# Even layer's row sums added up on GpSimd, and one attention tile's norm and scores moved ahead of an output projection

**Profile.** One profiled execution on the slowest core, in us unless ns is written; L12 is line 12 of the kernel. 1 busy time (PEld: TensorE's weight loads), 2 busy tenths in 40 slices (PEclk: granted clock), 3 DMA queues, 4 the chain that ended last, 5 costly groups with the idle time before them and its releaser, 6 DMA issues.

```text
span 3331.1 us, 49947 instructions; the slowest of 8 cores (3307.4 to 3331.1 us)
## 1 busy us (share of the span) xinstructions
PE 3129.2 (94%) x17206; PEld 1519.2 (46%) x17206; DVE 1394.6 (42%) x2458; ACT 1174.9 (35%) x2292; POOL 413.6 (12%) x392
## 2 busy tenths in 40 slices
PE   5999999799999999999998677999999999999998
PEld 1655555344444444444444444444444444444443
DVE  2444445466322434454213877565422233222222
ACT  2656555455212211211223454545322223222311
POOL 4111011000100000000002431100001011110100
PEclk9999999899999999999999888999999999999999
DMA  9676668485621122224015767786621011101100
GB/s 193 131 167 153 149 167 224 114 197 165 153 70 38 39 76 70 66 75 113 35 39 158 169 142 148 139 207 166 169 47 51 1 51 51 51 1 51 51 26 26
DMA packets 198531, 344.60 MB, mean 103 GB/s; under 512 B 100752, under 2 KB 131728, under 8 KB 192400
## 3 DMA queue, kind: packets, MB, share of 16 engines
q1 hardware_dynamic: 168112, 248.55, 24.4%
q0 software_dynamic: 30176, 92.86, 16.0%
HBM read 269.52 MB, written 115.89 MB: 116 GB/s over the span
## 4 chain that ended last, share of the span: by engine, by line
PE 82%; DMA 8%; ACT 3%; SPq 3%; DVE 2%; issue 2%; POOL 0%; ACTq 0%; DVEq 0%; POOLq 0%
PE ps L688 76%; SPq L353 2%; PE ps L825 2%; DMA wkT<-ca_wk 2%; DMA wvT<-ca_wv 2%; DMA xA<-x 1%; ACT sq L1059 1%; PE ps L657 1%; DMA xA<-scr_res 1%; DMA xB<-scr_res 1%; PE ps L742 1%; PE ps L881 1%; DMA scr_res<-xB 1%; DMA gy<-gys 1%; DVE xn L1374 1%
## 5 line engine op out<-in xcount | busy, mean ns | idle before, releaser
L688 PE MATMUL ps<-xn,wgu 128*128 128x512 bf16 x5632 | 1229.4, 380 | 3.2 <-DVE xn L1374 2.6
L688 PEld LDWEIGHTS ps<-xn,wgu 128*128 128x128 bf16 x5632 | 551.5, 98 | 671.3 <-issue 12.0
L1285 ACT ACTIVATE scr<-ps 128x512 f32<-128x512 f32 x352 | 210.2, 597 | 1348.8 <-PE ps L688 1313.2
L688 PE MATMUL ps<-hid,wdn 128*128 128x512 bf16 x2816 | 612.7, 380 | 2.1 <-DVE u L1850 2.1
L1765 DVE TENSOR_TENSOR hid<-scr,ps 128x512 bf16<-128x512 f32 x352 | 241.6, 688 | 851.1 <-PE ps L688 561.0
L688 PEld LDWEIGHTS ps<-hid,wdn 128*128 128x128 bf16 x2816 | 275.8, 98 | 335.7 <-issue 5.0
L688 PE MATMUL ps<-xn,l_wi 128*128 128x512 bf16 x1024 | 235.2, 387 | 8.8 <-DVE xn L1374 4.5
L688 PE MATMUL ps<-cpt,cvw 128*128 128x512 bf16 x1024 | 233.6, 388 | 5.7 <-ACT cpt L1259 5.7
L1388 DVE TENSOR_TENSOR xB<-xB,ps 128x512 f32<-128x512 f32 x152 | 103.0, 687 | 322.1 <-PE ps L688 320.1
L688 PE MATMUL ps<-cm,xn 128*128 128x512 bf16 x1024 | 223.8, 379 | 0.0
L680 POOL TENSOR_TENSOR rstd<-sq 128x512 f32<-128x512 bf16 x23 | 26.5, 1154 | 1463.0 <-ACT sq L1059 1463.0
(11 more groups left out here) (267 smaller groups left out, 2771.9 us busy)
## 6 DMA issues: line engine op xcount, KB each, us to landing
xA<-scr_res SPq DMA_DIRECT2D x100, 512.0 KB, 6.5
scr_res<-xB SPq DMA_DIRECT2D x60, 512.0 KB, 3.6
xB<-scr_res SPq DMA_DIRECT2D x60, 512.0 KB, 6.7
scr_res<-xA SPq DMA_DIRECT2D x48, 512.0 KB, 3.2
wgu<-ffn_gu POOLq DMA_DIRECT2D x22, 1024.0 KB, 12.5
xA<-x SPq DMA_DIRECT2D x32, 512.0 KB, 14.3
xB<-xp SPq DMA_DIRECT2D x32, 512.0 KB, 9.4
scr_res<-xC POOLq DMA_DIRECT2D x32, 512.0 KB, 9.2
```

What stands on the lines that cost most here:

```text
L688: i = pe.matmul(pb, lhs(k), rhs(k), start=k == 0, stop=k == n - 1)
L1285: a.activation(self.scr[:, hc % 2, :], self.bank_of(("ga", li, u, hc)), AF.Silu).then_inc(A.up(("ev", "ga", li, u, hc)))
```

**Starting point.**

| what | value |
|---|---|
| time, median of 3 runs (lowest, highest) | 3320.28 us (3317.45, 3802.24) |
| profiled execution, its own time | 3332.74 us |
| its span on the slowest core; all cores | 3331.1 us; 3307.4 to 3331.1 us |
| granted TensorE clock, mean of each core | 0.976 to 0.980 |
| busy: TensorE, VectorE, ScalarE, GpSimd | 94%, 42%, 35%, 12% |
| chain that ended last: TensorE, DMA, ScalarE | 82%, 8%, 3% |
| one square on ScalarE (line 1059), mean of 256 | 622 ns |

**Reference program.**

```python
for i in range(DEPTH):                       # DEPTH 2: layer 0 even, layer 1 odd
    if i % 2 == 0:
        hn = rmsnorm(x, e_norm[j])
        a_u, a_v, b_a, b_g = split(hn @ e_w_in[j])          # 1024 -> 4 x 512
        out_a = gmlp_spatial_gate(gelu(a_u), gelu(a_v), ...) # layernorm, 128-position mix
        out_b = conformer_conv(b_a, b_g, ...)                # GLU, causal conv(31), layernorm, silu
        mix = concatenate([out_a, out_b]) @ e_w_out[j]
    else:
        ...                                  # state-space layer
    x = x + mix
    x = x + cross_attention(rmsnorm(x, ca_norm[i]), rmsnorm(mem, ca_mem_norm[i]), wq, wk, wv, wo)
    x = x + swiglu(rmsnorm(x, ffn_norm[i]), wg, wu, wd)
return rmsnorm(x, final_norm)
```

**Patch.** The seven even-layer norms after the first, and the first norm of C0, are added to `PRE`: GpSimd adds up their squares, right after `fill`, and TensorE does one multiplication for each where it did eight. That multiplication now stands behind the output projection of the tile before (in tile 0 behind the first fold), ahead of `fold_mvw`. ScalarE's order stays: squares, then the evictions of the last projections (`aug`), then the norm. At the end of the pass the sums, the norm and the scores of C0's tile 1 stand ahead of the last even output projection instead of inside and behind it, with the turns of tile 0.

```diff
--- before.py
+++ after.py
@@ -33,7 +33,7 @@
         NORMS.append(("F1", _u + 1))
 BEFORE = {k: (NORMS[n - 1] if n else None) for n, k in enumerate(NORMS)}
 
-PRE = [(ps, i) for ps in ("F0", "F1") for i in range(1, NT)] + [("L1", i) for i in range(NT)] + [("FN", i) for i in range(NT)]
+PRE = [("L0", i) for i in range(1, NT)] + [("C0", 0)] + [(ps, i) for ps in ("F0", "F1") for i in range(1, NT)] + [("L1", i) for i in range(NT)] + [("FN", i) for i in range(NT)]
 ZT_AT = [(4, 12), (4, 16)] + [(5, hc) for hc in range(1, 18, 3)]
 GAIN = {"L0": G_E, "C0": G_CA, "F0": G_FFN, "L1": G_O, "C1": G_CA + 8, "F1": G_FFN + 8, "FN": G_FIN}
 PASS_BEFORE = {"C0": "L0", "F0": "C0", "L1": "F0", "C1": "L1", "F1": "C1"}
@@ -517,6 +517,7 @@
 
             g.wait_ge(self.hsh_in.s, self.hsh_in[i])
             g.tensor_copy(self.hsh[:, :, 0:8, 1:4], self.hsh[:, :, 32:40, 0:3]).then_inc(G.up(("fill", i)))
+            self.pool_presum(g, ("L0", i + 1) if i + 1 < NT else ("C0", 0))
             for k in range(4):
                 g.wait_ge(A.s, A["ev", "cv", i, k])
                 g.tensor_copy(self.y16[:, 4 * k:4 * k + 4, :], self.ysh[:, 4 * k:4 * k + 4, :]).then_inc(G.up(("y16", i, k)))
@@ -701,6 +702,8 @@
         self.pe_lnsums(pe, NT - 1)
         for b in range(1, 4):
             self.pe_scores(pe, 0, 0, b)
+        self.pe_sums(pe, ("C0", 1), range(8))
+        self.pe_ahead(pe, 0, 0)
         self.pe_even_out(pe, NT - 1)
         for u in range(NT):
             self.pe_cross(pe, 0, u)
@@ -806,12 +809,13 @@
             pe.wait_ge(self.wi_in[3].s, self.wi_in[3]["all"])
         for fc in range(4):
             self.group(pe, ("au", i, fc), "a", lambda dc: self.l0_wi[:, 3, dc, fc * 128:(fc + 1) * 128], lambda dc: xn[:, dc, :], 8)
-        self.pe_sums(pe, ("L0", i + 1) if i + 1 < NT else ("C0", 0), range(8))
         if i > 0:
             self.pe_even_out(pe, i - 1)
-            self.pe_fold_mvw(pe, i)
         else:
             self.pe_fold_kv(pe, i)
+        self.pe_presum(pe, ("L0", i + 1) if i + 1 < NT else ("C0", 0))
+        if i > 0:
+            self.pe_fold_mvw(pe, i)
         pe.wait_ge(self.hsh_in.s, self.hsh_in[i])
         pe.wait_ge(G.s, G["fill", i])
         hs = self.hsh[:].rearrange("p b n t -> p b (n t)")
@@ -855,8 +859,6 @@
         pe.wait_ge(V.s, V["ga", i, 3])
         pe.wait_ge(self.bs_in.s, self.bs_in[i])
         for dc in range(8):
-            if i == NT - 1 and dc == 3:
-                self.pe_sums(pe, ("C0", 1), range(8))
             self.group(pe, ("eo", i, dc), "v", lambda k: self.l0_wo[:, k, dc * 128:(dc + 1) * 128],
                        lambda k: self.ga[:, k, :] if k < 4 else self.bs[:, k - 4, :], 8)
 
@@ -898,7 +900,7 @@
     def pe_cross(self, pe, li, u):
         P, A = self.P, self.A
         cvw, cpt = self.ca[li][1], self.ca[li][4]
-        if (li, u) != (1, 0):
+        if u > 0:
             self.pe_ahead(pe, li, u)
         nxt = self.cross_next(li, u) if (li, u) != (1, 0) else None
         late = u + 1 == NT
@@ -1267,9 +1269,11 @@
         nxt = self.cross_next(li, u)
         for b in range(4):
             if u + 1 < NT:
-                if b == 3 and nxt is not None:
+                if b == 3 and nxt is not None and u > 0:
                     self.act_squares(a, nxt, range(4))
                 self.act_exp(a, li, u + 1, b)
+        if nxt is not None and u == 0:
+            self.act_squares(a, nxt, range(4))
         if nxt is not None:
             self.act_squares(a, nxt, range(4, 8) if u + 1 < NT else range(8))
             self.act_rstd(a, nxt)
@@ -1403,9 +1407,9 @@
             self.dve_max(v, 0, 0, b)
             self.dve_weights(v, 0, 0, b - 1)
         self.dve_weights(v, 0, 0, 3)
+        self.dve_norm(v, ("C0", 1), ("s", 0, 0, 3, 1))
+        self.dve_softmax(v, 0, 1)
         for dc in range(8):
-            if dc == 4:
-                self.dve_norm(v, ("C0", 1), ("s", 0, 0, 3, 1))
             self.dve_resid(v, "L0", NT - 1, dc, ("eo", NT - 1, dc))
         for u in range(NT):
             self.dve_cross(v, 0, u)
@@ -1746,7 +1750,7 @@
         self.dve_weights(v, li, u, 3)
 
     def dve_cross(self, v, li, u):
-        if u + 1 < NT and (li, u) != (1, 0):
+        if 0 < u < NT - 1:
             self.dve_softmax(v, li, u + 1)
         nxt = self.cross_next(li, u)
         for dc in range(8):
```

**Estimate beforehand.** The prediction took TensorE to set the pace in the even pass. Its terms, 43 + 15.5 + 8 - 1 = 65 us more than before, gave 3385 us, range 3360 to 3404.

**Effect.** Change in run time: +2.4%.

The changed kernel is slower: ratio to before 1.0235, 95% interval 1.0212 to 1.0259, so about 3399 us for 3321.45. The forecast was 3385 us with a range of 3360 to 3404. In some runs of this 8-core program one die runs at a lower granted clock: the plain median of the six timed runs (3505.37 us) contains three such runs and the ratio leaves them out, but it counts one of 3416.01 us with a die at 0.96, beside the two in which both dies kept 0.97, which took 3383.96 and 3388.82 us, 1.020 times the mean of the four comparable runs of before (3319.3 us). The profiled execution's own time is 3383.96 us, its span 3382.3 us on core 0; the spans of all cores lie between 3362.1 and 3382.3 us, and the clocks between 0.967 and 0.972.

What follows compares the result with a forecast made beforehand.

Steps and rivals of the forecast that it cites:

- Removing seven of eight steps of the norm's sum: Even pass, steady tile: one of eight sum steps stays on TensorE, removing about 2.9 us of work and waiting per tile.
- The wait ahead of the projection's fifth group: Even pass, output projection: TensorE idles 8.2 us until late evictions free banks for groups 4 to 7.
- From the fill copy to the fifth group: Even pass: DMA wait ahead of the fill copy lasts until 416.85; the first needed eviction comes at 422.5.
- The lower granted clock after the wait: Even pass, projection's second half: four matmuls take 1.86 us instead of 1.02 after idling, adding 1.8 us.
- Six steady tiles: Even pass: 5.4 us later projection end plus 1.8 us for the clock in each tile, 43 us in all.
- The last tile: End of even pass: fill comes behind the whole projection; second half starts about 14 us later, plus 1.5 for the clock.
- Tile 0: Start of even pass: the convolution, which waits for the fill anyhow, now waits for seven additions too, costing 8 us.
- The step that failed: Start of C0: scores ahead of the last projection fill a 12.6 us DMA wait but finish no sooner; 1 us gained.
- the forecast total of 65 us: Whole kernel: 43 us steady tiles, 15.5 last tile, 8 first tile, less 1 gained at C0.
- The case that I had named for the other side: Even pass: evictions not waited for, GpSimd's sums hidden behind the output projection, leaving 3308 us; no separate chance given.

**Why the prediction was right in the even pass and wrong at the start of C0.**

The main cause of the slowdown is a chain of program orders in the even pass. GpSimd's additions of squares were put behind its fill copy, which waits for a transposing DMA; ScalarE can write squares 4 to 7 only as GpSimd consumes; the evictions of the last four input projections stand behind these squares; and the output projection's fifth group needs a PSUM bank that these evictions free. TensorE stood there six times for 38.4 us in all and once for 16.9 us in the last tile. With the sums moved and nothing else changed the kernel took 1.018 times the time before. With the same additions placed ahead of the fill copy it took 0.998 times. With the additions left behind the fill copy but the evictions placed ahead of square 4, TensorE no longer waited for evictions, and the cores took about 27 us more than before instead of 53. The Trainium skill ("Perfetto Trace Analysis", section "Matmuls") advises rotating matmul groups through the PSUM banks so that the eviction of one overlaps the next group's matmuls; this kernel rotates through all eight, and the trace shows the condition: with the evictions late, the ring ran dry after four groups.

- Removing seven of eight steps of the norm's sum was said to free 2.9 us of TensorE per tile. It does: with the additions ahead of the fill copy, where nothing held the projection up, steady tiles were 3.2 us shorter (185.39 against 195.04 us for three).
- The wait ahead of the projection's fifth group, in tiles 1 to 6, was put at 8.2 us. It was 5.4 to 7.2, because the fill copy came earlier: 8.7 us after the projection's start, not 9.5, in the tile with the longest of these waits. From the fill copy to the fifth group 5.65 us were worked out and 5.57 measured (441.67 to 447.24).
- The lower granted clock after the wait was put at 1.8 us. In the same tile the second half of the projection took 9.3 us (447.24 to 456.58) instead of 6.9, so 2.4.
- Six steady tiles were to cost 43 us in all. On core 0 they cost 36.2 (397.7 us before, 433.9 after, from the first convolution to the seventh). This term was too large by a sixth, mostly for the shorter wait.
- The last tile, where the fill copy comes late, with 4 MB of loads beside the transposing DMA, was put at 15.5 us and cost 13.3; the wait there was 16.9 us. Tile 0, where the convolution waits for the seven additions, was put at 8 us and cost 9.8.
- The step that failed is the start of the cross-attention pass, C0. I had said that the scores placed ahead of the last output projection fill a wait of 12.6 us for a DMA but come no sooner, so that 1 us is gained. The stretch from the last convolution to the norm sum of C0's tile 2 took 13.0 us more. I had followed TensorE's own order and not what the projection delivers: counted from the last convolution it started 20.2 us later (58.2 us against 38.0) and ended 14.3 us later, its result in xB was stored later, and C0's tile 2, which is loaded into xB behind that store, gave its first square 13.0 us later (93.6 us against 80.6). TensorE waited 22.4 us for it where it had waited 8.2. With this half of the change alone the kernel took 1.0032 times the time before; with only the sums and the norm ahead of the projection and the scores behind it, 0.9979 times.

The terms of core 0 add up, for tile 0, the earlier start, tiles 1 to 6, the last tile, the start of C0 and all that follows: 9.8 - 3.2 + 36.2 + 13.3 + 13.0 - 1.1 = 68.0 us, and its span grew by 67.9. That the forecast total of 65 us came so near was partly luck: terms too large by 9 us in tiles 1 to 7 stood against one missed by 14. The measured ratio of 1.0235 lies near the limit of 2% between the two outcomes to which I had given 0.53 (within 2%) and 0.45 (slower). The case that I had named for the other side, that the projection does not wait for the evictions, did not occur.

**What to carry to other kernels.**

When work is moved to an idle engine, look for what that engine waits for just ahead of the new place, and then for who waits for its result in a fixed order: a buffer ring of four squares and a ring of eight banks carried one DMA's lateness to TensorE. The same additions cost 1.8% behind that wait and gained 0.2% ahead of it. When work is put into a wait, ask also what it pushes back: filling 12.6 us of idle time with scores delayed the one projection whose result frees the buffer for a later tile, while moving the norm sum alone, which fits into the wait, cost nothing.

**What the runs showed of the hardware.**

One addition of 128 x 512 float32 took 1.157 us on GpSimd where VectorE took 0.686 us for its residual addition of the same shape (which reads one operand from PSUM). The Trainium skill ("GPSIMD Engine Reference", section "Engine selection") puts two-input elementwise work on GpSimd at about half VectorE's speed; here the factor is 1.7. Seven more additions per tile did not lengthen VectorE's residual additions: 0.686 us in both kernels. Other work of the two engines did meet. Four scalings of the layernorm on VectorE (`vn`, 128 x 512) took 1.91 us in the steady tiles of both kernels and 3.4 to 3.65 us where GpSimd's additions ran beside them, in the kernel that has the evictions ahead of square 4. Not expected: the fill copy on GpSimd, 0.51 us in nearly every tile, took 2.60 to 4.90 us in the last even tile on seven cores, with its additions ahead of it. It had begun while VectorE ran eight operations of the norm (5.38 us, both tensor inputs in SBUF), and on each of these cores it ended 0.4 us behind the last of them. On the eighth core it took 0.52 us and the norm 0.25 us more. So one small copy can be held through several operations of VectorE in a row; a norm that starts later was not tried.
